# Merge to retrieval scores of the first three tiles, run inside the experts' block by the class of the later tiles

## The chip, the cores and the metric

The kernel runs on one core of a Trainium2 chip. Times are device microseconds (us) of one execution. Before the change three runs took 4403.72, 4414.4 and 4438.14 us; their median is 4414.4. The profile and the trace come from one further execution of 4422.59 us.

Names of engines: PE is TensorE (matmul; PEld is its weight load), DVE is VectorE, ACT is ScalarE, POOL is GpSimd, SP is SyncE, which here issues most loads. Transfers are done by 16 DMA engines.

## The reference

One layer of a streaming encoder for a prompt of 1024 tokens and 8 requests of 16 new tokens each, 1152 tokens in all, width 1024, float32. Two branches mix the tokens (forgetting attention, and an mLSTM matrix memory), both are projected, gated and merged, and a retrieval over 16384 single-neuron experts (PEER) follows.

```python
def trunk_layer(x, c, token_mix, ...):
    sh1, sc1, gt1, sh2, sc2, gt2 = jnp.split((jax.nn.silu(c) @ w_mod + b_mod)[:, None, :], 6, axis=-1)
    h = rms_norm(x) * g_norm1 * (1.0 + sc1) + sh1
    z = h @ w_in + b_in
    aq, ak, av, af, bq, bk, bv, bi, bf, bo, ga, gb = jnp.split(z, _split_points(), axis=-1)
    ...
    ha, hb, state = token_mix(qa, ka, va, lfa, qb, kb, vb, ib, lfb)
    hb = (rms_norm(hb) * g_hb).reshape(bsz, L, B_WIDTH).astype(x.dtype) * jax.nn.sigmoid(bo)
    merged = jax.nn.sigmoid(ga) * (ha @ w_pa) + jax.nn.sigmoid(gb) * (hb @ w_pb)
    x = x + gt1 * (merged @ w_o)
    h2 = rms_norm(x) * g_norm2 * (1.0 + sc2) + sh2
    y = peer(h2.reshape(bsz * L, D_MODEL), w_pq, sub_keys, expert_u, expert_v).reshape(bsz, L, D_MODEL)
    return x + gt2 * y, state

def peer(x, w_pq, sub_keys, expert_u, expert_v):
        q = (xi @ w_pq).reshape(P_BLOCK, P_HEADS, 2, P_HALF)
        s = jnp.einsum('thpd,hpkd->thpk', q, sub_keys).astype(jnp.float32)
        sv, si = lax.top_k(s, P_TOPK)
        ...
        act = jax.nn.gelu(jnp.einsum('thkd,td->thk', expert_u[eidx], xi).astype(jnp.float32), approximate=False)
        return jnp.einsum('thk,thkd->td', (g * act).astype(xi.dtype), expert_v[eidx])
```

From `merged` to `s` is what the change moves, for the first 384 tokens.

## The kernel before

**Tiling.** The 1152 tokens are nine tiles of 128. Three tiles make a chunk of 384 columns (TC). Activations are kept transposed, features on the 128 partitions: hT is the normalised input, eight blocks of 128 features by 1152 columns; branchT takes the residual x1. The first chunk (tiles 0 to 2) is computed ahead by blocks of the program, the other two inside the last block.

**Order of the program.** Each `nc.Block()` is a set of five instruction streams, one for each engine, that all end before the next block starts. In order stand the modulation, the first norm, projections, attention and mLSTM of the first chunk (phase_mlstm_rows, L719, computes the mLSTM's row statistics), and then for that chunk:

- phase_merge (L1051): four blocks of the output gate bo and eight pairs of merge gates with the two branch projections, each gate block eight matmuls of 128x128 by 384 and each branch block four. Two weight buffers, loaded by SP. DVE forms `mergedT`.
- phase_out (L1152): eight blocks of the output projection, x1 = x + gate * result into branchT.
- phase_norm (L298): RMS norm, shift and scale of x1 into hT (h2), in two halves of four feature blocks.
- phase_turn (L1199): transposes x1, h2 and the gate of the second residual (g2) to rows, tile by tile, and stores them to memory (x1_rows, h2_rows, g2_rows; g2 for each of the nine tiles). Three units of x1, three of h2 and two of gates; POOL widens the gates with copies first (L1223, L1225).
- phase_retrieval_scores (L1267): for each of eight heads a query of eight matmuls, and scores against two sets of 128 keys, stored to score_rows.
- phase_experts (L2649): all the rest, from about 962 us on.

**The experts' block.** It works through 48 units, a unit being one head of one of the six tiles in ORDER (0, 1, 2, 6, 7, 8). For a unit DVE chooses (`choose`: best of the sums of scores, indices), POOL gathers 16 expert rows of u for each token, DVE forms dot products, ACT the GELU, POOL gathers 16 rows of v, and DVE sums them up. The three tiles of DENSE (3, 4, 5) multiply all experts on PE instead, at the end of the block. Between the units each engine does pieces of the work on the later chunks, at places written out in lists ("beats"): the class Project (their input projections; L1421 is what SP loads at its start), Later (their attention and mLSTM), Streams, and Rest (L2169). Rest does for chunks 1 and 2 what phase_merge to phase_retrieval_scores do for chunk 0, in methods for each engine (tensor, scalar_merge, vector_out, sync_score and so on), with three weight buffers in `side`. It takes tile sums into hT, writes the rows of x1 and the scores, and of chunk 2 alone the rows of h2, since chunk 1 is dense.

**What sets the order.** Nothing schedules: each engine runs its own program in the order of the code, and semaphores hold it. SP and ACT issue DMAs in program order too. On SP a load that waits for a buffer holds all loads behind it. On DVE the first `choose` comes first, and then a function `dots` that takes turns between dot products, pieces of choosing and beats.

## Time and profile before

| stage of the profiled execution | from, us | to, us | PE busy | DVE busy | granted clock | GB/s |
|---|---|---|---|---|---|---|
| opening gates bo of the merge, with the block's start | 648 | 677 | 22.64 | 2.23 | 0.87 | 108 |
| merge, pairs of gates and branches | 677 | 802 | 123.78 | 13.18 | 1.00 | 93 |
| output projection | 802 | 853 | 43.54 | 5.16 | 0.93 | 113 |
| norm | 853 | 871 | 5.43 | 6.54 | 0.79 | 0 |
| turn to rows and stores | 871 | 903 | 10.29 | 4.90 | 0.61 | 306 |
| queries and scores | 903 | 956 | 51.94 | 7.16 | 0.95 | 107 |
| start of the experts' block, first choice | 956 | 977 | 6.60 | 8.67 | 0.59 | 244 |
| first dot products, projection | 977 | 1042 | 35.93 | 46.45 | 0.76 | 317 |
| dense tiles | 2870 | 4300 | 1299.19 | 1249.38 | 0.96 | 405 |
| profiled execution, span of the trace | | 4420.7 | 3411.9 | 3112.0 | 0.87 | 278 |
| profiled execution, its own time | | 4422.59 | | | | |
| median of three runs | | 4414.4 | | | | |

How to read it: a stage is a stretch of the span, counted from its start, and "busy" is how long the engine worked in it. The granted clock is what the throttle gave TensorE, as a share of full speed (1.00 is 2.4 GHz, 0.50 is 1.2). The span of the trace is 1.9 us shorter than the execution's own time.

In the rows below, a row of a timeline has the start in us, the duration in us of a run of like instructions, the engine (SPq, ACTq: an engine that issues a DMA), the line of the kernel, the operation with its output <- inputs, the shape, and the number of instructions. In brackets stands how long the engine was idle before, and what released it. Names beginning with `in_` are inputs of the kernel.

### The profile page before, as it was taken

What the parts mean: (1) busy time and instruction counts of PE and PEld (TensorE: products, weight loads), DVE (VectorE), ACT (ScalarE), POOL (GpSimd) and SP (SyncE); (2) the same over time, 40 slices, a digit from 0 to 9 for tenths busy, and PEclk for the clock granted to TensorE, in tenths of its full rate; (3) what the DMA queues carried; (4) which work ended last, traced back from release to release, by engine and by line L of the source; (5) the groups of instructions that cost most, each with busy time, mean ns of one, the idle gap of its engine ahead of it and who ended that gap; (6) DMA issues with size and microseconds to landing.
All of it is one profiled execution on the core that took longest, in us unless ns stands there. A gap on an engine that the chain in (4) does not pass through costs nothing.

```text
span 4420.7 us, 37034 instructions
## 1 busy us (share of the span) xinstructions
PE 3411.9 (77%) x11284; PEld 1999.8 (45%) x11284; DVE 3112.0 (70%) x6072; ACT 779.3 (18%) x1337; POOL 1813.0 (41%) x1566
## 2 busy tenths in 40 slices
PE   5766859766787579774789666898999899889980
PEld 2434445444535445453455455454444444444430
DVE  1143131127788888887679889788888888898896
ACT  1141020103203311232111244110000000000000
POOL 0000000015565556722123412466666666666664
PEclk8877979987899789895899877899999999999995
DMA  6201113268898899975667756899999999999996
GB/s 273 72 23 53 39 48 104 96 223 323 331 328 283 277 338 388 356 238 185 207 232 265 251 169 184 327 409 409 407 409 396 407 409 396 409 392 409 409 401 244
DMA packets 458430, 1228.92 MB, mean 278 GB/s; under 512 B 41380, under 2 KB 186420, under 8 KB 456188
## 3 DMA queue, kind: packets, MB, share of 16 engines
q0 software_dynamic: 221184, 805.40, 48.4%
q1 hardware_dynamic: 130048, 211.41, 13.9%
q10 hardware_dynamic: 107024, 210.04, 12.7%
q8 instruction: 79, 1.29, 0.1%
q14 instruction: 95, 0.78, 0.1%
HBM read 1159.91 MB, written 66.79 MB: 277 GB/s over the span
## 4 chain that ended last, share of the span: by engine, by line
DVE 27%; DMA 19%; PE 16%; issue 9%; POOL 4%; ACT 2%; SPq 1%; ACTq 0%; DVEq 0%; POOLq 0%
DMA expert_rows<-in_expert_u,expert_index 10%; DVE expert_rows L3090 9%; PE ps_all L2268 5%; POOL expert_rows L2866 4%; DMA expert_rows<-in_expert_v,expert_index 3%; DVE acc L3108 3%; PE ps_all L1480 2%; DVE keep L2540 2%; PE ps_all L2291 1%; DMA hT<-in_w_blk 1%; PE ps_all L1730 1%; PE ps_all L1693 1%; PE ps_all L1468 1%; PE ps_all L1696 1%; PE ps_all L2567 1%
## 5 line engine op out<-in xcount | busy, mean ns | idle before, releaser
L2866 POOL DMA_INDIRECT expert_rows<-in_expert_v,expert_index x768 | 918.6, 1196 | 788.1 <-DVE dots L3090 464.0
L2866 POOL DMA_INDIRECT expert_rows<-in_expert_u,expert_index x768 | 885.7, 1153 | 834.3 <-DVE acc L3108 416.4
L3108 DVE SCALAR_TENSOR_TENSOR acc<-expert_rows,weights,acc 128x1024 f32<-128x1024 f32 x756 | 943.2, 1287 | 122.8 <-DMA expert_rows<-in_expert_v,expert_index 119.6
L3090 DVE CUSTOM_DVE_ANT_0 expert_rows<-expert_rows,h_rows_sb 128x1024 f32<-128x1024 f32 x768 | 916.6, 1222 | 76.6 <-DMA expert_rows<-in_expert_u,expert_index 68.0
L2587 PE MATMUL ps_all<-branchT,side 128*128 128x512 f32 x1536 | 734.5, 631 | 133.6 <-DVE side L2552 132.5
L2578 PE MATMUL ps_all<-hT,branchT 128*128 128x384 f32 x2048 | 683.0, 487 | 14.1 <-DMA branchT<-in_expert_uT 14.1
L2587 PEld LDWEIGHTS ps_all<-branchT,side 128*128 128x128 f32 x1536 | 304.8, 202 | 524.4 <-issue 340.1
L2578 PEld LDWEIGHTS ps_all<-hT,branchT 128*128 128x128 f32 x2048 | 390.0, 190 | 313.0 <-issue 75.7
L2268 PE MATMUL ps_all<-hT,side 128*128 128x384 f32 x1152 | 396.0, 502 | 42.0 <-ACT hT L2349 18.5
L2268 PEld LDWEIGHTS ps_all<-hT,side 128*128 128x128 f32 x1152 | 224.1, 196 | 201.9 <-ACT hT L2349 19.1
L2567 PE MATMUL ps_all<-keep 128*128 128x128 f32 x768 | 151.9, 371 | 80.2 <-DVE keep L2540 55.6
L2522 ACT ACTIVATE side<-ps_all 128x384 f32<-128x384 f32 x128 | 60.2, 489 | 760.5 <-PE ps_all L2578 760.2
L1468 PE MATMUL ps_all<-hT 128*128 128x320 f32 x512 | 157.7, 472 | 47.2 <-DMA hT<-in_w_blk 47.2
L2567 PEld LDWEIGHTS ps_all<-keep 128*128 128x128 f32 x768 | 138.3, 271 | 94.0 <-DVE keep L2540 88.2
L2936 ACT ACTIVATE gelu<-dots 128x16 f32<-128x16 f32 x48 | 10.3, 215 | 834.8 <-DVE dots L3090 829.9
L1468 PEld LDWEIGHTS ps_all<-hT 128*128 128x128 f32 x512 | 106.3, 209 | 97.9 <-DMA hT<-in_w_blk 51.2
L620 POOL COPY sel_pair<-keep 128x256 f32 x4 | 1.6, 399 | 348.9 <-POOLq L68 279.2
L2492 ACT ACTIVATE branchT<-ps_all 128x512 f32<-128x512 f32 x96 | 102.2, 1065 | 124.5 <-PE ps_all L2567 124.4
L2540 DVE TENSOR_TENSOR keep<-keep,iota 128x1024 f32<-128x1024 f32 x96 | 117.0, 1219 | 9.6 <-ACT keep L2483 9.6
L1093 PE MATMUL ps_gate<-hT,w_gate_ring 128*128 128x384 f32 x320 | 107.6, 492 | 7.7 <-DMA w_gate_ring<-in_w_blk 5.9
L1223 POOL COPY gate_tiles<-modT 128x1024 f32<-128x1024 f32 x1 | 1.0, 1042 | 270.6 <-POOLq L300 270.6
L904 POOL COPY sel_head<-keep 128x128 f32 x4 | 1.5, 375 | 244.3 <-POOLq L68 174.8
(416 smaller groups left out, 4195.6 us busy)
## 6 DMA issues: line engine op xcount, KB each, us to landing
branchT<-in_expert_uT ACTq DMA_DIRECT2D x128, 512.0 KB, 7.1
branchT<-in_expert_vj ACTq DMA_DIRECT2D x128, 512.0 KB, 9.4
w_mod_ring<-in_w_mod SPq DMA_DIRECT2D x12, 2048.0 KB, 17.2
gate_rows<-branchT ACTq DMA_DIRECT2D x12, 2048.0 KB, 10.4
keep<-gate_rows ACTq DMA_DIRECT2D x32, 768.0 KB, 12.4
side<-in_w_blk SPq DMA_DIRECT2D x40, 512.0 KB, 6.4
expert_rows<-in_expert_u,expert_index POOLq DMA_INDIRECT x768, 15.2
expert_rows<-in_expert_v,expert_index POOLq DMA_INDIRECT x768, 10.4
```

What stands on the lines that cost most here:

```text
L1093: mm = pe.matmul(ps_g[:, j, c, 0:TC], w[:, j, k, :], hT[:, k, c * TC:(c + 1) * TC], start=(k == 0), stop=(k == KD - 1))
L1468: mm = pe.matmul(ps[:, 2 * (n % 2) + c, 0:self.HALF], self.w[n % 3][:, k, :], hT[:, k, TC + c * self.HALF:TC + (c + 1) * self.HALF], start ...
L1480: mm = pe.matmul(ps[:, 6 + n % 2, :], hT[:, k, TC + t * P:TC + (t + 1) * P], self.wr[r % 2][:, k, :], start=(k == 0), stop=(k == KD - 1))
L2268: mm = pe.matmul(ps[:, n % 4, 0:TC], self.w[:, n % WEIGHTS, k, :], src(k), start=(k == 0), stop=(k == KD - 1))
L2492: act.activation(self.stage[:, u % 2, :, 4 * at:4 * at + 4].rearrange("p j t -> p t j"), self.ps[:, b % 4, :].rearrange("p (t j) -> p t j" ...
L2540: dve.tensor_tensor(own, self.dT[:, d, 0:2, t:t + 4].unsqueeze(3).to_broadcast([P, 2, 4, PK]), self.iota[:, :, :].unsqueeze(2).to_broadcas ...
L2567: mm = pe.matmul(ps[:, b % 4, n * PK:(n + 1) * PK], self.one[b % 4][:, 0, n, :], self.one[b % 4][:, 1, n, :], start=True, stop=True)
L2578: mm = pe.matmul(ps[:, e % 2, 0:TC], self.uT[:, e % 4, k, :], self.h2T[:, k, :], start=(k == 0), stop=(k == KD - 1))
L2587: mm = pe.matmul(ps[:, 2 + 2 * d + c, :], self.W[:, e % 4, d * P:(d + 1) * P], self.vj[:, e % 4, c * 512:(c + 1) * 512], start=(e == 0), s ...
L2866: pool.indirect_dma_start(rows[:, r % ROWS, :], None, io[table], bass.IndirectOffsetOnAxis(ap=eidx[:, q % 3, k:k + 1], axis=0)).then_inc(r ...
L3090: dve.tensor_tensor_reduce(rows[:, r % ROWS, :], rows[:, r % ROWS, :], h2[:, :], 1.0, 0.0, ALU.mult, ALU.add, dot[:, j, k:k + 1]).then_inc ...
L3108: dve.scalar_tensor_tensor(own, rows[:, r % ROWS, :], wgt[:, j, k:k + 1], own, ALU.mult, ALU.add).then_inc(row_used, 1)
```

## The change

The five functions phase_norm, phase_merge, phase_out, phase_turn and phase_retrieval_scores are deleted with their blocks. In their place `rest[0]`, a third object of the class Rest for chunk 0, runs as the first thing in the experts' block on every engine, and without interleaving: DVE, ACT and PE do its methods one after another before their first beat. Where Rest for the later chunks writes the merged result over hT, that of chunk 0 writes it into the buffer of the expert rows, which is not in use yet (`apart`).

What else differs for chunk 0: three weight buffers instead of two; PE takes h2's transposes ahead of the queries and those of x1 behind the scores; the norm is done in one piece and not in halves; ACT issues the stores of rows and scores. On SP the 2 MB of row weights that the later projection wants (`sync_wr(0)`) come ahead of rest[0]'s loads, since their buffer is free; the first rows of h2 and the first two scores are loaded between query weights, behind waits for the stores of these rows; the projection's first weights go into hT when all of PE's main matmuls of chunk 0 are done, its second row weights (into `side`) when all scores are computed, and its biases (into branchT) when all rows are stored. The totals by which a later object counts its semaphores on are now methods (`totals`, `until`) and no constant.

The rows of the gate g2 move to phase_mlstm_rows: POOL copies (nine), 16 transposes by PE, two copies by ACT and two stores, of 512 KB each, instead of one store for each of the nine tiles. Ones that DVE set at the start of the projection are set later.

```diff
+            for n in range(2):
+                sp.wait_ge(gate_copied, n + 1)
+                sp.dma_start(g2_rows[n], gate_row[:, n, :]).then_inc(gate_stored, 16)
...
+        @block.gpsimd
+        def _(pool):
+            pool.tensor_copy(gate[:, 0], modT[:, MOD_GATE2:MOD_GATE2 + KD, 0:1].to_broadcast([P, KD, P])).then_inc(gate_built, 1)
+            for b in range(NB):
+                pool.tensor_copy(gate[:, 1, :, b * LS:(b + 1) * LS],
+                                 modT[:, MOD_GATE2:MOD_GATE2 + KD, 1 + b:2 + b].to_broadcast([P, KD, LS])).then_inc(gate_built, 1)
...
+                for k in range(KD):
+                    mm = pe.transpose(ps_gate[:, n, k * P:(k + 1) * P], gate[:, n, k, :], consts_ident)
+                mm.then_inc(gate_turned, 1)
...
+                act.wait_ge(gate_turned, n + 1)
+                act.activation(gate_row[:, n, :], ps_gate[:, n, :], ACT.Copy).then_inc(gate_copied, 1)
...
-def phase_merge(nc, io, hT, haT, hbT, mT):
...
-    def sync_start(self, sp):
+    def sync_start(self, sp, first):
+        sp.wait_ge(first.s.main_psum, first.past["main_psum"] + first.GROUPS)
         self.sync_w(sp, 0)
         self.sync_w(sp, 1)
+        sp.wait_ge(first.s.s_psum, first.past["s_psum"] + PH)
+        self.sync_wr(sp, 1)
+
+    def sync_bias(self, sp, first):
+        first.rows_done(sp, first.units)
         for r in range(3):
             sp.dma_start(self.br[r], self.io["b_row"][r:r + 1, :].to_broadcast([P, 512]).rearrange("p (h d) -> p h d", h=BH)
                          ).then_inc(self.br_loaded, 16)
-        self.sync_wr(sp, 0)
...
         if n == 0:
+            for j in range(2):
+                dve.memset(self.row[j][:, :, BD:V1], 1.0).then_inc(self.preset, 1)
             dve.wait_ge(self.br_loaded, 48)
             dve.wait_ge(self.preset, 3)
...
+        self.merged = merged
...
-        self.h2_units = FIRST if self.streams else 0
+        self.h2_units = 0 if self.tiles[0] in DENSE else FIRST
...
+    def totals(self):
...
-            main(OUT + b, lambda k: hT[:, k, 0:TC])
+            main(OUT + b, lambda k: self.merged[:, k, :])
...
-        dve.tensor_tensor(self.hT[:, b, 0:TC], self.sg[:, 2 * b % 4, :], self.sg[:, (2 * b + 1) % 4, :], ALU.add).then_inc(self.s.merged, 1)
+        dve.tensor_tensor(self.merged[:, b, :], self.sg[:, 2 * b % 4, :], self.sg[:, (2 * b + 1) % 4, :], ALU.add).then_inc(self.s.merged, 1)
...
+        apart = rows[:, 0:FIRST, :].rearrange("p r d -> p (r d)").rearrange("p (k t) -> p k t", k=KD)
+        rest = [Rest(io, signals[1], 0, *towards, apart)]
+        for c in (1, 2):
+            rest.append(Rest(io, signals[1], c, *towards, hT[:, :, 0:TC], earlier=rest[-1]))
...
+            rest[0].tensor(pe)
             project.tensor(pe)
...
-            load_h2(0)
-            for q in range(2):
-                load_scores(q)
-            project.sync_start(sp)
+            project.sync_wr(sp, 0)
+            for b in range(4):
+                rest[0].sync_bo(sp, b, None)
+            for b in range(KD):
+                rest[0].sync_merge(sp, b)
+            for b in range(KD):
+                rest[0].sync_out(sp, b)
+            for b in range(PH):
+                rest[0].sync_score(sp, b)
+                if b == 2:
+                    load_h2(0)
+                if b in (3, 4):
+                    load_scores(b - 3)
+            project.sync_start(sp, rest[0])
             load_scores(2)
+            project.sync_bias(sp, rest[0])
...
+            act.wait_ge(bb_loaded, 16)
+            for b in range(4):
+                rest[0].scalar_sigmoid(act, b, BLK_BO + b)
+            for b in range(KD):
+                rest[0].scalar_merge(act, b)
+            rest[0].scalar_norm(act)
+            for b in range(PH):
+                rest[0].scalar_score(act, b)
+            rest[0].scalar_end(act)
             weigh(0)
...
+            for b in range(4):
+                rest[0].vector_bo(dve, b)
+            for b in range(KD):
+                for _ in rest[0].vector_merge(dve, b):
+                    pass
+            for b in range(KD):
+                rest[0].vector_out(dve, b)
+            for _ in rest[0].vector_norm(dve):
+                pass
             project.vector_start(dve)
             dve.wait_ge(iota_loaded, 16)
             for _ in choose(0):
...
-        first = ExitStack()
-        mT = Mem(nc, first).sb("mergedT", [P, KD, TC])
-        phase_merge(nc, io, hT, haT, hbT, mT)
-        phase_out(nc, io, mT, modT, branchT)
-        first.close()
-        phase_norm(nc, branchT, hT, ones, A2, modT, MOD_SHIFT2)
-        phase_turn(nc, branchT, hT, modT, ident, x1_rows, h2_rows, g2_rows)
-        phase_retrieval_scores(nc, io, hT, score_rows)
         phase_experts(nc, io, keep, gqk, (masks, negF, rows, cols, states, (q_rows, qk_b, kb_rows, vb_rows)), (streams_q, streams_f), hT, branchT, modT, A2, ident, ones, score_rows, x1_rows, h2_rows, g2_rows, gate_rows)
```

SP at the start of the experts' block, before. `side` and `hT` are large buffers on the chip; `in_w_blk` and `in_w_row` are the input projection's weights by column blocks and by rows:

```order
L2825 DMA iota<-in_iota 128x16
L2826 DMA iota<-in_iota 128x256
L2827 DMA b_blocks<-in_b_blk 128x36
L2761 DMA h_rows_sb<-h_rows 128x1024
L2747 DMA scores<-score_rows 128x256 x2
L1398 DMA hT<-in_w_blk 128x8x128 x2
L1425 DMA branchT<-in_b_row 128x4x128 x3
L1403 DMA branchT<-in_w_row 128x8x512
L1403 DMA side<-in_w_row 128x4096
```

The same start of the block on SP after the change, where rest[0] begins behind the row weights:

```order
L2518 DMA iota<-in_iota 128x16
L2519 DMA iota<-in_iota 128x256
L2520 DMA b_blocks<-in_b_blk 128x36
L1078 DMA branchT<-in_w_row 128x8x512
L1904 DMA side<-in_w_blk 128x1024 x6
L1911 DMA side<-in_w_paT 128x512
L1911 DMA side<-in_w_pbT 128x512
```

The 2 MB into branchT, third from the end of the rows of before, now stand ahead of the first gate weights; these are six 512 KB loads into three buffers, so that the fourth waits for PE.

SP further on after the change, from the keys of the scores to the biases. `h_rows` and `score_rows` are what rest[0] has stored:

```order
L1944 DMA side<-in_sub_keysT 128x1024
L1904 DMA side<-in_w_pqT 128x1024 x3
L2455 DMA h_rows_sb<-h_rows 128x1024
L1904 DMA side<-in_w_pqT 128x1024
L2442 DMA scores<-score_rows 128x256
L1904 DMA side<-in_w_pqT 128x1024
L2442 DMA scores<-score_rows 128x256
L1904 DMA side<-in_w_pqT 128x1024
L1073 DMA hT<-in_w_blk 128x8x128 x2
L1078 DMA side<-in_w_row 128x4096
L2442 DMA scores<-score_rows 128x256
L1106 DMA branchT<-in_b_row 128x4x128 x3
```

The load of h2's rows and those of the first two scores, which stood behind all of the scores' block, now stand between the query weights. Two query weights stand ahead of these rows already, so the weight ahead of the first scores is the sixth.

PE before, from the turn to the first projection. ps_turn, ps_query and ps_scores are accumulators; the two lines of query and scores are a loop that is passed four times:

```order
L1236 MATMUL ps_turn<-consts,branchT 128x128 x24
L1236 MATMUL ps_turn<-consts,hT 128x128 x24
L1236 MATMUL ps_turn<-consts,gate_tiles 128x128 x16
L1201 UNCONDITIONAL_BRANCH
L1305 UNCONDITIONAL_BRANCH
L1307 UNCONDITIONAL_BRANCH
L1307 ISA
L1310 REGISTER_ALU
L1312 MATMUL ps_query<-hT,w_pq_ring 128x384 x16
L1315 REGISTER_ALU
L1321 MATMUL ps_scores<-head_keys,head_query 128x128 x12
```

PE after the change, from the output projection (whose input is in the expert rows' buffer) to the second head's scores:

```order
L1960 MATMUL ps_all<-expert_rows,side 128x384 x64
L1992 MATMUL ps_all<-side,consts 128x384 x8
L1970 MATMUL ps_all<-consts,hT 128x128 x24
L1960 MATMUL ps_all<-hT,side 128x384 x16
L2011 MATMUL ps_all<-side 128x128 x6
L1960 MATMUL ps_all<-hT,side 128x384 x8
L2011 MATMUL ps_all<-side 128x128 x6
```

The 24 transposes of x1 (`consts,branchT`) and the 16 of the gates no longer stand ahead of the first query; those of x1 follow the last scores, ahead of the projection, and those of the gates are in phase_mlstm_rows.

## Rows read from the trace of the kernel before

**Rows 1.** Busy time by engine in two stretches, the merge's and a later tile's.
```profile
677.00:802.00 125.00, 123.78 (x384) 72.58 (x382) 13.18 (x24) 9.30 (x16) 0.00 (x0) 1.00 0.29 93
...
1604.00:1700.00 96.00, 95.64 (x297) 56.42 (x298) 82.83 (x149) 12.71 (x19) 66.56 (x53) 1.00 1.02 406
```

**Rows 2.** Timeline, mLSTM's end to the merge's end: start, duration, engine, line, operation.
```profile
648.84 11.02 SPq L1080 DMA_DIRECT2D w_gate_ring<-in_w_blk  x3
...
652.49 22.32 PE L1093 MATMUL ps_gate<-hT,w_gate_ring 128*128 128x384 f32 x64 [5.88 <-DMA w_gate_ring<-in_w_blk]
...
801.66 0.56 DVE L1148 TENSOR_TENSOR mergedT<-mergedT,gated 128x384 f32 x1
```

**Rows 3.** Timeline, output projection to scores.
```profile
808.34 43.54 PE L1182 MATMUL ps_o_proj<-mergedT,w_o_ring 128*128 128x384 f32 x128 [7.56 <-DMA w_o_ring<-in_w_oT]
...
852.15 0.62 DVE L1192 SCALAR_TENSOR_TENSOR branchT<-ps_o_proj,modT,branchT 128x384 f32 x1 [4.54 <-PE ps_o_proj L1182]
...
865.87 4.89 ACT L323 ACTIVATE hT<-hT,modT,A 128x384 f32<-128x384 f32 x8 [4.41 <-DVE hT L342]
...
902.81 13.12 PE L1312 MATMUL ps_query<-hT,w_pq_ring 128*128 128x384 f32 x32 [21.47 <-DMA w_pq_ring<-in_w_pqT]
...
953.01 1.93 PE L1321 MATMUL ps_scores<-head_keys,head_query 64*128 64x128 f32 x24
```

**Rows 4.** Timeline, the experts' block begins: first choice, projection, first inverse root.
```profile
967.63 0.29 DVE L2957 MAX8 half_best<-scores 128x8 f32<-128x128 f32 x1 [5.57 <-DMA scores<-score_rows]
...
970.40 20.37 PE L1468 MATMUL ps_all<-hT 128*128 128x320 f32 x64 [15.46 <-DMA hT<-in_w_blk]
...
1017.30 0.77 ACT L1493 ACTIVATE side<-ps_all,b_blocks 128x640 f32<-128x640 f32 x1
...
1018.89 2.50 PE L1458 MATMUL ps_all<-side,keep 128*128 128x320 f32 x4 [28.13 <-ACT side L1499]
...
1023.71 0.74 ACT L1509 ACTIVATE side<-side 128x640 f32<-128x640 f32 x1
...
1041.34 0.90 DVE L1522 SCALAR_TENSOR_TENSOR side<-side,gqk 128x640 f32<-128x640 f32 x1
```

**Rows 5.** DMA issues: count, KB each, median us from issue to landing.
```profile
w_rowsB<-in_w_row ACTq DMA_DIRECT2D x2, 2048.0 KB, 9.3
...
score_rows<-side ACTq DMA_DIRECT2D x16, 384.0 KB, 8.5
...
score_rows<-score_ring ACTq DMA_DIRECT2D x8, 384.0 KB, 2.8
```

**Rows 6.** Timeline, the class at later tiles: norm, turn, queries.
```profile
2444.15 0.94 ACT L2343 ACTIVATE side<-branchT 128x384 f32<-128x384 f32 x2 [0.49 <-DVE branchT L2422]
...
2453.52 0.56 DVE L2428 TENSOR_SCALAR side<-ps_all 128x384 f32<-128x384 f32 x1 [4.34 <-PE ps_all L2300]
...
2455.19 2.54 DVE L2431 RECIPROCAL side<-side 128x384 f32<-128x384 f32 x1
...
2459.95 3.35 DVE L2434 TENSOR_TENSOR hT<-branchT,side 128x3072 f32<-128x3072 f32 x1
...
2469.07 5.35 PE L2278 MATMUL ps_all<-consts,hT 128*128 128x128 f32 x24 [15.66 <-DVE hT L2446]
...
2474.22 5.56 PE L2268 MATMUL ps_all<-hT,side 128*128 128x384 f32 x16
...
1811.08 12.96 PE L2268 MATMUL ps_all<-hT,side 128*128 128x384 f32 x32 [18.46 <-ACT hT L2349]
...
1825.17 5.43 PE L2268 MATMUL ps_all<-hT,side 128*128 128x384 f32 x16
...
1866.50 1.75 PE L2319 MATMUL ps_all<-side 64*128 64x128 f32 x12 [1.96 <-ACT side L2373]
```

**Rows 7.** Timeline, the scan of the mLSTM rows, and the gate copies.
```profile
388.75 2.55 DVE L774 TENSOR_TENSOR_SCAN row_M<-row_d 4x1152 f32<-4x1152 f32 x1
...
872.30 1.95 POOL L1225 COPY gate_tiles<-modT 128x128 f32<-128x128 f32 x8
```

More of the change, by code:

```diff
@@ L716, in _, with phase_mlstm_rows @@
             dve.wait_ge(out_taken, 4 * U)
-def phase_mlstm_rows(nc, io, gates, lf, rows, cols):
+def phase_mlstm_rows(nc, io, gates, lf, rows, cols, modT, consts_ident, g2_rows):
     with ExitStack() as ctx:
@@ L803, in _ @@
         def _(act):
+            for n in range(2):
+                act.wait_ge(gate_turned, n + 1)
+                act.activation(gate_row[:, n, :], ps_gate[:, n, :], ACT.Copy).then_inc(gate_copied, 1)
             act.wait_ge(turned, 1)
@@ L1513, in vector_start @@
         dve.memset(self.eps[:, :], EPS).then_inc(self.preset, 1)
-        for j in range(2):
-            dve.memset(self.row[j][:, :, BD:V1], 1.0).then_inc(self.preset, 1)
     def vector_blk(self, dve, n):
@@ L2735, in _ @@
                     streams.tensor(pe)
-                rest[c].tensor(pe)
+                rest[c + 1].tensor(pe)
             dense.tensor(pe)
@@ L2791, in beat @@
                 kind, c = kind
-                L, R = later[c], rest[c]
+                L, R = later[c], rest[c + 1]
                 if kind == "attend":
@@ L2800, in beat @@
                         if c:
-                            rest[0].rows_done(sp, rest[0].units)
+                            rest[1].rows_done(sp, rest[1].units)
                         L.sync_head(sp, 0)
@@ L2901, in beat @@
                 kind, c = kind
-                L, R = later[c], rest[c]
+                L, R = later[c], rest[c + 1]
                 if kind == "attend":
@@ L3043, in beats @@
                     kind, c = kind
-                    L, R = later[c], rest[c]
+                    L, R = later[c], rest[c + 1]
                     if kind == "blank":
@@ L3215, in build @@
         mem = ExitStack(); b = Mem(nc, mem)
-        phase_mlstm_rows(nc, io, gates, lf, rows, cols)
+        phase_mlstm_rows(nc, io, gates, lf, rows, cols, modT, ident, g2_rows)
         qkb = b.sb("qkbT", [P, 8, TN])
```

381 lines of the change are left out of this document (41 added, 340 removed).

## Prediction

> **What bounds the kernel now.** I read the busy shares by slice first. PE and DVE take turns up to about a fifth of the span, and only from there on are both near full and the DMA engines loaded. Next I read the table of stretches and the timelines of PE, DVE, ACT and SP from the end of the mLSTM to the first expert units. Up to 968 us the program is a row of blocks, one after another, and the experts' block, which fills the rest of the span of 4420.7 us, starts only when the last of them is over. The stretch that the change rewrites runs from the first weight load of the merge at 648.84 to the first choice of experts on DVE at 967.63 [rows 2, 4]. In it one thing works at a time. From 677 to 802 PE is busy 123.78 of 125 us at a granted clock of 1.00, DVE 13 us [rows 1]. Between its pieces PE stands still: 6.1 us from the merge's last DVE operation (802.22) to the first output matmul (808.34), 18 us for the norm (852.77 to 870.76), and 32.05 us from there to the first query matmul at 902.81 [rows 2, 3]. Scores end at 954.94, and 12.7 us later DVE takes up the first scores [rows 3, 4].
>
> So an early microsecond in this stretch is worth a microsecond, as long as the experts' block then moves as a whole. What starts its clockwork is told by rows 4. PE begins its projection at 970.40, does two blocks in 20.37 us and then idles 28.13 us, for an eviction by ACT that stands behind the first GELU. ACT begins evicting at 1017.30 and has finished the first block's inverse root at 1024.45. DVE multiplies with it only at 1041.34, where its program places it among the dot products. So DVE's program, thus the first choice, sets the pace here, and PE has slack.
>
> **The change, part by part.** I follow the new program on the old time axis.
>
> *Entry.* SP now issues three small loads (about 1.3 us), then 2 MB of row weights for the later projection, and only behind them the merge's first weight. A 512 KB load with nothing ahead lands 3.65 us after its issue (648.84 to 652.49) [rows 2]; a 2 MB load takes 9.3 us [rows 5]. If the first weight isn't held up, PE starts at 653.9; if it stands fully behind, at 662.5. I take 659, nearer to the second, since both are on one queue: 6.5 us late.
>
> *Merge and output projection.* The same matmuls: 149.7 us from the first matmul to the last sum on DVE (652.49 to 802.22) [rows 2]. Weights now have three buffers instead of two, and the class ran its 8-and-4 pattern at clock 1.00 later, 95.64 busy of 96 us under a full DMA [rows 1]. So 808.7. The 6.1 us of a new block and its first load go, for that weight is already there; the x columns (192 KB) are loaded during the first output block. With 44.4 us (808.34 to 852.77) [rows 3], the norm begins at 853.1. The row weights have eaten what the block boundary gave.
>
> *Norm.* It was done in halves, 18.0 us. The class does eight squares alternating with sums, 2444.15 to 2453.52, 9.4 us; mean, root and inverse to 2457.73, 4.2; one multiply of 3.35 [rows 6]; eight affine steps, 4.9 [rows 3]. That is 21.9 us, a loss of 3.9: 875.0.
>
> *What leaves the path.* The eight transposed units, the nine stores of gate rows behind them and two block boundaries made the 32.05 us to the first query matmul. Now three h2 units are turned first, and PE's turn plus first query took 10.7 us (2469.07 to 2479.78) [rows 6], so that query ends at 885.7 and began at about 880.2, 22.6 us earlier than 902.81. The x1 units go behind the scores. Gate rows move into the mLSTM's row phase: nine POOL copies (eight took 1.95 us), 16 transposes, two ACT copies, two stores. DVE scans there until 391.30 and is what PE and ACT wait for [rows 7]. I cost this at nothing; without that cover it would be at most some 5 us. The extra score and h2 stores that went to an unused tile fall away too: nothing beyond the boundaries already counted.
>
> *First choice.* Before, all eight heads had to be scored and stored. Now SP loads head 0's scores behind the weight that waits for the third query. A query in a run of them takes 5.43 us (57.2 us for eight heads, 1811.08 to 1868.25) [rows 6]; the second and the third, with head 0's scores of at most 1.75 between them, make some 12: 897.7. The store of head 0 (2.8 us [rows 5]) is over by then. SP's issue and a load of some 4 us bring DVE to 902.5, against 967.63: **65.1 us earlier**. Queued on SP behind these waits are later query weights, three buffers ahead.
>
> *What PE and ACT do meanwhile.* Scores end at 880.2 + 57.2 = 937.4. Then the last store, three x1 units with two row buffers and PE's wait for the third: before, the gap to the projection was 15.5 us (954.94 to 970.40); I take 13 to 20, so PE starts its projection at 950 to 957, only 13 to 20 us earlier than before. From 953.5, two blocks (20.4 us) and some 5 us of sums and of ACT's logarithm and exponential (part of the 7.15 us that it took from 1017.30 to 1024.45) put the first inverse root at 979. DVE's place for it would be 1041.34 - 65.1 = 976.2. So DVE waits about 3 us: 62.5 remain. ACT's evictions start about 53 us earlier, which the 17 us between 1024.45 and 1041.34 absorb.
>
> The Trainium skill ("DMA: Bandwidth & Descriptors", section "Issuing engines are not separate DMA queues") says that transfers started by any engine share the same 16 DMA engines and interleave. The trace agrees: the score store takes 2.8 us where nothing gathers and 8.5 us beside the gathers [rows 5]. This speaks against the change, since gathers now begin while heads are still being scored, and it is the second rival below.
>
> *Sum.* Own time of the profiled execution 4422.6 (span 4420.7, 1.9 around it). 4422.6 - 62.5 = 4360. The median of the runs shown is 4414.4, 8.2 lower. I put **4356**.
>
> **Rivals.**
> *First: only PE's earlier start counts.* If the projection's ring of PE, ACT, stores and weight loads, not DVE, set the pace from the start, the gain is PE's 13 to 20 us: 4406. Against it stands PE's idle 28.13 us [rows 4]; for it, that this idleness has to be just large enough.
> *Second: the wait moves to the last stores.* Scores and x1 rows leave beside the new gathers. With 8.5 us in place of 2.8 for each of three stores in line, ACT is held 17 us longer, the first inverse root comes at 996 and the lead falls to 45: 4378.
> *Third: the change doesn't do what it says,* and the first scores reach DVE only when all heads are scored, because SP, which loads them, is held by other waits until then. The first choice would start at 937.4 + 2.8 + 4 = 944, a lead of 24: 4399. For it: SP works its list in order, and every entry ahead carries a wait for PE. Against it: only the weight that waits for the third query stands ahead.
> *Fourth, slower: PE's clock.* PE's work in the stretch is 123.8 + 43.5 + 57.2 + 22.3 for the opening gates = 247 us [rows 1, 2, 3, 6], nearly all at the upper level, 2.4 GHz. At 1.2 GHz it would add 247 and give 4607. It decides from 62.5 us of such work on, a quarter of it. For it: after gaps PE is slow, the turn's 24 transposes took 5.35 us and one query 5.56 [rows 6]. Against it: 677 to 802 and 1604 to 1700 are at 1.00 with the same waits [rows 1]. The Trainium skill ("TensorE: Matmul & The Clock Gate", section "Why this matters for your kernels") says that idle gaps between bursts throw PE back to the lower level; by that rule only the starts of pieces are slow, as the trace has it. I keep it small.
>
> **How the numbers follow.** Forecast 0.62 (4338 to 4376: first weight 5 us either way, norm down to 18 or up to 26, store and load path 6 either way, projection ring some 10). Second rival 0.16 (4372 to 4390). First and third 0.14 (4395 to 4422). A larger gain, if the row weights cost nothing and boundaries more, 0.03. Slower by the fourth or a queue that I overlook, 0.05. The range from 4330 to 4402 leaves out about 2 in 10. One per cent is 44 us, about what a measurement can tell from no change. Faster than that: the forecast, two thirds of the second rival and the larger gain, 0.75; within 1%: 0.20; slower: 0.05.
>
> **What would show it.** In the new profile: PE's first gate matmul near 659; the merge at the 7.74 us of now for each gate block with its branch (123.78 / 16); the first query near 880; the first best-of-eight on DVE near 902 while PE still scores heads; the projection near 953; the first inverse root multiplied near 979; and everything from there to the end some 62 us earlier. I am wrong if DVE starts early and then waits long at that multiply or for the projection's rows (first and second rival), if the stretch of merge shows a granted clock under 1.00, or if a later stage takes longer than it did.

## Result and the profile after

| | median, us | runs | ratio to the kernel before, 95% interval |
|---|---|---|---|
| kernel before | 4413.73 | 4 | |
| changed kernel | 4364.02 | 4 | 0.988 [0.9862, 0.9899] |
| the changed kernel again, in the rounds of the experiments | 4366.22 | 4 | 0.9884 [0.9869, 0.9899] |

The change makes the kernel faster by 49.7 us of the median, 1.2%. The forecast was 4356, a gain of 58. The profiled execution took 4371.27 us, its span 4369.4, which is 51.3 shorter than the 4420.7 of before.

Not all of a difference between two single executions belongs to the change. The first load of the block that holds the merge goes out at 648.15 in the trace of before [rows 2] and at 645.22 after. TensorE's granted clock in the first 100 us, where no line was changed, differs as well, 0.81 and 0.86. So stages are compared below from that first load on. From there to the end it is 3772.5 us before and 3724.2 after, 48.3 less.

These rows are the timeline of the changed kernel from that load to the merge's end (start, duration, engine, line, operation, count, idle time before it). They answer to [rows 2]:

```profile
645.22 0.33 SPq L2518 DMA_DIRECT2D iota<-in_iota  x1
...
646.54 0.67 SPq L1078 DMA_DIRECT2D branchT<-in_w_row  x1
647.25 18.08 SPq L1904 DMA_DIRECT2D side<-in_w_blk  x4
...
656.51 13.95 PE L1960 MATMUL ps_all<-hT,side 128*128 128x384 f32 x33 [12.82 <-DMA side<-in_w_blk]
...
806.52 0.56 DVE L2096 TENSOR_TENSOR expert_rows<-side 128x384 f32<-128x384 f32 x1
807.14 41.55 PE L1960 MATMUL ps_all<-expert_rows,side 128*128 128x384 f32 x128 [1.31 <-DVE expert_rows L2096]
```

The first matmul comes 11.3 us after the block's first load, against 4.3 before: the 2 MB of row weights (646.54) stand ahead of the gate weight. At 807.14 the output projection follows the last sum at once, where a block boundary stood [rows 3]. The busy table by stretch (columns as in [rows 1]) shows the merge as it was, 123.74 of 125 us at clock 1.00:

```profile
677.00:802.00 125.00, 123.74 (x384) 72.69 (x383) 12.83 (x23) 9.30 (x16) 0.00 (x0) 1.00 0.31 104
```

Then the norm, the turn of h2, the first choice and the projection, in the timeline of after ([rows 3] and the start of [rows 4]):

```profile
848.72 0.62 DVE L2106 SCALAR_TENSOR_TENSOR branchT<-ps_all,modT,side 128x384 f32<-128x384 f32 x1 [4.54 <-PE ps_all L1960]
...
863.39 4.89 ACT L2041 ACTIVATE hT<-hT,modT,A 128x384 f32<-128x384 f32 x8 [6.01 <-DVE hT L2126]
...
868.33 5.38 PE L1970 MATMUL ps_all<-consts,hT 128*128 128x128 f32 x24 [12.19 <-ACT hT L2041]
873.50 10.88 PE L1960 MATMUL ps_all<-hT,side 128*128 128x384 f32 x32
...
894.96 0.29 DVE L2668 MAX8 half_best<-scores 128x8 f32<-128x128 f32 x1 [31.60 <-DMA scores<-score_rows]
...
945.76 19.27 PE L1147 MATMUL ps_all<-hT 128*128 128x320 f32 x64 [6.53 <-ACT side L2051]
```

DVE chooses at 894.96, while PE still scores heads (the last scores run at 926.83). That is 249.7 us after the block's first load, against 319.5 before (967.63 [rows 4]): a lead of 69.8 us. PE's projection starts 300.5 after it, against 322.3: 21.7 earlier. DVE's start has thus gained 48 us more than PE's, and the next rows show where part of that goes:

```profile
970.83 0.88 DVE L1199 SCALAR_TENSOR_TENSOR side<-side,gqk 128x640 f32<-128x640 f32 x1 [4.39 <-ACT side L1188]
...
984.20 11.91 PE L1147 MATMUL ps_all<-hT 128*128 128x320 f32 x32 [18.08 <-DMA hT<-in_w_blk]
...
1001.90 0.88 DVE L1199 SCALAR_TENSOR_TENSOR side<-side,gqk 128x640 f32<-128x640 f32 x1 [21.80 <-ACT side L1188]
```

The first inverse root is multiplied after a wait of 4.39 us. The second comes 31.1 us behind it. Before it came 13.45 behind, as these rows of the trace of before show, with SP's issue of the third and fourth weight and PE's third block:

```profile
1002.66 1.27 SPq L1398 DMA_DIRECT2D hT<-in_w_blk  x2
...
1021.19 10.18 PE L1468 MATMUL ps_all<-hT 128*128 128x320 f32 x32
...
1054.79 0.88 DVE L1522 SCALAR_TENSOR_TENSOR side<-side,gqk 128x640 f32<-128x640 f32 x1 [4.16 <-ACT side L1509]
```

After the change, PE stands 18.08 us for the third weight block of the projection, and DVE, which needs what follows from it, 21.80. Why that weight is late is told by the chain of work from the last scores to it (start, duration, what), in the trace of after:

```profile
929.03 7.09 DMA score_rows<-side
...
937.25 7.36 DMA x_rows<-side
...
945.74 6.98 DMA x_rows<-side
...
952.78 0.39 SPq L1106
...
954.37 4.67 SPq L2442
959.09 25.07 DMA hT<-in_w_blk
984.20 11.91 PE ps_all L1147 x32
```

On SP the third weight stands behind the biases (L1106) and a load of scores (L2442), and the biases wait for x1's rows, which ACT stores behind the scores. The stores run beside the gathers. So the weight goes out at 959.09, and it takes 25.07 us to land. In the trace of before the same 512 KB, issued at 1002.66, took 6.4 to 7.2. The gathers alone don't make the difference: two of x1's stores, of 512 KB too, landed beside them in 7.36 and 6.98 us. The waits of SP from 850 to 1010, and those of ACT from 900 to 1000 (engine, line, what it waited for: us in total, times, longest) put the stores at 20 us on either:

```profile
SPq L2059 <- DMA x_rows<-side: 19.6, 1, 19.6
```

```profile
ACT side L2070 <- PE ps_all L2011: 20.1, 5, 4.7
ACT side L2051 <- DMA score_rows<-side: 7.2, 1, 7.2
ACT L2586 <- DMA x_rows<-side: 7.1, 1, 7.1
ACT side L2051 <- DMA x_rows<-side: 6.0, 1, 6.0
```

This table follows the lead through the kernels' own milestones, each in us after the block's first load. A GELU row is the start of ACT's GELU of that expert unit (units are counted from 0); 48 of them are in each trace.

| milestone | before | after | lead |
|---|---|---|---|
| first choice (DVE) | 319.5 | 249.7 | 69.8 |
| first inverse root (DVE) | 393.2 | 325.6 | 67.6 |
| second inverse root (DVE) | 406.6 | 356.7 | 49.9 |
| GELU of unit 1 | 407.9 | 357.9 | 50.0 |
| GELU of unit 10 | 1008.3 | 953.1 | 55.2 |
| GELU of unit 20 | 2158.2 | 2103.9 | 54.3 |
| GELU of unit 47 | 3680.7 | 3627.0 | 53.7 |
| end of the span | 3772.5 | 3724.2 | 48.3 |

Between the first and the second inverse root 17.7 us are lost. All that comes later keeps the rest within some 6 us.

### The profile page after: what moved, and what is told of

Read it like the earlier page. It is cut to its first block, busy times and chain, and to the rows that moved or that the text cites. A ratio compares the mean times of both kernels' runs of the same rounds, so it can differ in the third digit from the quotient of the medians.

```text
span 4369.4 us, 36478 instructions
## 1 busy us (share of the span) xinstructions
PE 3400.2 (78%) x11284; PEld 1990.7 (46%) x11284; DVE 3099.9 (71%) x6059; ACT 790.8 (18%) x1362; POOL 1825.7 (42%) x1558
## 4 chain that ended last, share of the span: by engine, by line
DVE 26%; PE 22%; DMA 20%; issue 9%; POOL 4%; ACT 3%; SPq 1%; ACTq 0%; DVEq 0%; POOLq 0%
DMA expert_rows<-in_expert_u,expert_index 10%; PE ps_all L1960 10%; DVE expert_rows L2801 9%; POOL expert_rows L2570 4%; DMA expert_rows<-in_expert_v,expert_index 3%; DVE acc L2819 3%; PE ps_all L1159 2%; DVE keep L2232 2%; PE ps_all L1983 2%; DMA hT<-in_w_blk 2%; PE ps_all L1147 1%; PE ps_all L1409 1%; DMA x_rows<-side 1%; PE ps_all L1372 1%; DMA score_rows<-side 1%
## 5 line engine op out<-in xcount | busy, mean ns | idle before, releaser
L2270 PE MATMUL ps_all<-hT,branchT 128*128 128x384 f32 x2048 | 682.6, 487 | 13.7 <-DMA branchT<-in_expert_uT 13.7
L1960 PE MATMUL ps_all<-hT,side 128*128 128x384 f32 x1600 | 551.5, 502 | 57.2 <-ACT hT L2041 18.5
L2279 PEld LDWEIGHTS ps_all<-branchT,side 128*128 128x128 f32 x1536 | 304.6, 202 | 525.3 <-issue 340.4
L1960 PEld LDWEIGHTS ps_all<-hT,side 128*128 128x128 f32 x1600 | 311.5, 196 | 279.1 <-ACT hT L2041 19.1
L1983 PE MATMUL ps_all<-branchT,side 128*128 128x384 f32 x384 | 131.7, 486 | 0.0
L2093 DVE TENSOR_TENSOR side<-ps_all,side 128x384 f32<-128x384 f32 x48 | 26.6, 554 | 135.4 <-PE ps_all L1983 133.1
L1983 PEld LDWEIGHTS ps_all<-branchT,side 128*128 128x128 f32 x384 | 73.0, 190 | 50.9
## 6 DMA issues: line engine op xcount, KB each, us to landing
gate_rows<-branchT ACTq DMA_DIRECT2D x12, 2048.0 KB, 10.4
```

Source lines behind the costliest of these rows:

```text
L1960: mm = pe.matmul(ps[:, n % 4, 0:TC], self.w[:, n % WEIGHTS, k, :], src(k), start=(k == 0), stop=(k == KD - 1))
L1983: mm = pe.matmul(ps[:, 4 + m % 4, 0:TC], self.wp[:, m % 4, k, :], branchT[:, 4 * (m % 2) + k, self.cols], start=(k == 0), stop=(k == 3))
L2270: mm = pe.matmul(ps[:, e % 2, 0:TC], self.uT[:, e % 4, k, :], self.h2T[:, k, :], start=(k == 0), stop=(k == KD - 1))
L2279: mm = pe.matmul(ps[:, 2 + 2 * d + c, :], self.W[:, e % 4, d * P:(d + 1) * P], self.vj[:, e % 4, c * 512:(c + 1) * 512], start=(e == 0), s ...
```

## Experiments

Theory A after this reading: DVE's first choice sets the pace of the block's start, and about 18 us of its lead are lost to the late third weight. Against it stand two rivals. By one the lead of the choice buys nothing, and only PE's earlier start (21.7 us) and what else was shortened count. By the other the DMA engines are full, and a weight put ahead would only push gathers back. All medians and ratios are against the kernel before, run in the same rounds (its medians: 4419.04, 4420.73 and 4420.08 in the three sets).

| kernel | median, us | ratio, 95% interval | first choice | second inverse root | end |
|---|---|---|---|---|---|
| changed kernel again | 4366.22 | 0.9884 [0.9869, 0.9899] | 247.1 | 353.5 | 3715.8 |
| third weight early | 4350.74 | 0.9858 [0.9842, 0.9875] | 249.7 | 346.3 | 3705.2 |
| biases late | 4354.22 | 0.985 [0.9836, 0.9863] | 249.6 | 339.5 | 3704.1 |
| choice late | 4385.75 | 0.9924 [0.991, 0.9937] | 294.4 | 375.5 | 3736.7 |
| row weights late | 4352.05 | 0.9849 [0.9834, 0.9863] | 241.7 | 345.6 | 3702.0 |
| x1 first | 4359.01 | 0.9869 [0.9852, 0.9885] | 256.2 | 353.4 | 3713.7 |
| gate rows only | 4408.43 | 0.9971 [0.9962, 0.9981] | 309.8 | 395.4 | 3764.0 |
| three edits | 4347.66 | 0.9835 [0.9822, 0.9849] | 243.0 | 335.9 | 3702.9 |
| three edits again | 4346.50 | 0.9835 [0.9817, 0.9853] | 243.1 | 336.0 | 3691.4 |
| four edits | 4341.70 | 0.9812 [0.9793, 0.9831] | 249.6 | 334.0 | 3697.5 |

The last three columns are us after the block's first load in the profiled execution. The two profiles of the changed kernel end 8 us apart, so a difference of that size between the ends of two profiles tells nothing; medians and intervals decide.

The medians have a limit as well. The stretch ahead of the block, which no edit to the changed kernel touches, took 641.3 to 653.2 us in the profiles: 645.2 in both of the changed kernel, 651.1 and 653.2 with three edits, 643.7 with four. The difference is there by the scan of the mLSTM's rows (381.9 to 394.1), and TensorE's granted clock in the first 100 us runs from 0.79 to 0.88. A median holds that stretch too, so medians up to some 10 us apart don't tell by themselves which of two kernels has the faster block.

**The changed kernel again,** as the measure for the rest.

> The changed kernel once more, beside the three variants of it. 4364 us (4359 to 4371 before), about 50 us under the kernel before on this chip. Every theory expects this.

It took 4366.22, and again PE waits for the third weight, 15.68 us.

**The late weight, from two sides.** First the weight itself goes ahead:

```diff
         self.sync_w(sp, 1)
+        self.sync_w(sp, 2)
         sp.wait_ge(first.s.s_psum, first.past["s_psum"] + PH)
...
     def sync_blk(self, sp, n):
-        self.sync_w(sp, n + 2)
         if n >= 1:
+            self.sync_w(sp, n + 2)
             self.sync_blk_out(sp, n - 1)
```

> The changed kernel with the projection's third weight block loaded right behind the first two, ahead of the second row weights and of the biases. Theory A (that weight is late because SP holds it behind the biases, which wait for x1's stores): PE's idle 18.1 us ahead of the third block goes, the second inverse root is multiplied at 983 to 988 in place of 1001.9, and the time falls by 13 to 18 us, to 4346 to 4351. Theory B (the 16 DMA engines are full from 915 to 985, so 512 KB put ahead only push gathers back): the wait comes back at DVE's gathered rows, and the time stays within 4 us of the changed kernel, 4360 to 4368.

Measured 4350.74, 15.5 us under the changed kernel, as theory A has it. By the ratios it is 11.5 us, and the two intervals overlap at their ends. PE, DVE and ACT in its timeline:

```profile
965.43 8.78 PE L1148 MATMUL ps_all<-hT 128*128 128x320 f32 x32
...
981.08 11.52 PE L1148 MATMUL ps_all<-hT 128*128 128x320 f32 x32 [5.79 <-DMA hT<-in_w_blk]
```

```profile
970.30 0.89 DVE L1200 SCALAR_TENSOR_TENSOR side<-side,gqk 128x640 f32<-128x640 f32 x1 [5.61 <-ACT side L1189]
987.63 0.88 DVE L1200 SCALAR_TENSOR_TENSOR side<-side,gqk 128x640 f32<-128x640 f32 x1 [8.05 <-ACT side L1189]
```

```profile
981.88 0.79 ACT L1173 ACTIVATE side<-ps_all,b_blocks 128x640 f32<-128x640 f32 x1 [11.61 <-DMA q_rows<-side]
```

The third block runs at 965.43 without a wait. The second inverse root still waits 8.05 us, now for another store: ACT takes the third block's result only at 981.88, when the store of q rows that SP issued at 971.22 has landed. The fourth weight, still behind the biases, is late as well (5.79), but its block starts at 981.08 and ends after that root. DVE's longest wait for gathered rows between 940 and 1000 is 9.2 us, against 7.6: the price in gathers is there, and it is small.

Then the wait goes, and the weight stays in its place:

```diff
             load_scores(2)
-            project.sync_bias(sp, rest[0])
...
                 if kind == "block":
+                    if n == 3:
+                        project.sync_bias(sp, rest[0])
                     project.sync_blk(sp, n)
```

> The changed kernel with the load of the biases, and its wait for x1's stored rows, moved from ahead of SP's loop to the projection's fourth block. Theory A (SP's wait of 19.6 us for x1's stores holds the third weight): that weight goes out at 927 to 935 in place of 959, PE's idle 18.1 us goes, and the time falls by 13 to 18 us, to 4346 to 4351. Theory B (DMA engines full): within 4 us of the changed kernel.

Measured 4354.22, 12 us under the changed kernel, with intervals that stand apart, and 3 us short of theory A's range. The weight goes out at 931.18 (the row holds two issues, the second at 954.4), and the second inverse root follows the first at the distance of before, 13.7 us:

```profile
931.18 23.77 SPq L1073 DMA_DIRECT2D hT<-in_w_blk  x2
```

```profile
968.77 0.89 DVE L1199 SCALAR_TENSOR_TENSOR side<-side,gqk 128x640 f32<-128x640 f32 x1 [2.79 <-ACT side L1188]
982.49 0.88 DVE L1199 SCALAR_TENSOR_TENSOR side<-side,gqk 128x640 f32<-128x640 f32 x1 [4.44 <-ACT side L1188]
```

Two edits that share only the early weight bring about the same. The rival of the full DMA engines falls as far as this wait goes.

**What the early choice is worth.** The first h2 rows and two scores are loaded only when all heads are scored:

```diff
             for b in range(PH):
                 rest[0].sync_score(sp, b)
-                if b == 2:
-                    load_h2(0)
-                if b in (3, 4):
-                    load_scores(b - 3)
             project.sync_start(sp, rest[0])
+            load_h2(0)
+            for q in range(2):
+                load_scores(q)
```

> The changed kernel with the first h2 rows and the first two scores loaded only when all eight heads are scored, as before the change. Theory A (the first choice on DVE sets the pace, and today it loses some 22 us again at the second inverse root): the first choice comes at about 936 in place of 895, 41 us later, of which the 18 to 22 us of that wait are free, so the time rises by 16 to 25 us, to 4380 to 4389. Rival (only PE's earlier start counts, the early choice buys nothing): within 4 us of the changed kernel, 4360 to 4368. If all of the lead counted: 41 more, 4405.

Measured 4385.75, 19.5 us over the changed kernel, inside what theory A gives and outside the rival's:

```profile
942.38 0.29 DVE L2667 MAX8 half_best<-scores 128x8 f32<-128x128 f32 x1 [77.76 <-DMA scores<-score_rows]
...
1010.35 0.90 DVE L1199 SCALAR_TENSOR_TENSOR side<-side,gqk 128x640 f32<-128x640 f32 x1
1023.56 0.88 DVE L1199 SCALAR_TENSOR_TENSOR side<-side,gqk 128x640 f32<-128x640 f32 x1 [3.92 <-ACT side L1188]
```

The choice is 44.7 us later than in the changed kernel, not the 41 of the expectation; its loads now also stand behind the 2 MB of row weights. At the first inverse root DVE no longer waits at all, at the second 3.92 in place of 21.80, and the lag that is left there is 18.9 us. So the early choice is worth some 20 us of the gain. Whether it is worth more where the weights keep up was not run.

**The row weights.**

```diff
-            project.sync_wr(sp, 0)
             for b in range(4):
                 rest[0].sync_bo(sp, b, None)
             for b in range(KD):
                 rest[0].sync_merge(sp, b)
+                if b == 1:
+                    project.sync_wr(sp, 0)
```

> The changed kernel with the 2 MB of row weights loaded after the second pair of merge gates in place of ahead of the first gate weight. Theory A (they hold the first gate weight back): PE's first gate matmul comes some 4.5 us after its load is issued in place of 9.3, with the stretch to the first choice 6 to 7 us shorter, and the time falls by as much, to 4358 to 4361 where the changed kernel takes 4366. Rival (the first weight is late for the block's start, not for the row weights): no change, 4364 to 4368.

```profile
647.69 0.33 SPq L2518 DMA_DIRECT2D iota<-in_iota  x1
...
652.58 22.84 PE L1960 MATMUL ps_all<-hT,side 128*128 128x384 f32 x64 [6.42 <-DMA side<-in_w_blk]
```

The first matmul comes 4.9 us after the block's first load in place of 11.3: 6.4 us, as expected. The time fell by more than the 6 to 7: 0.9849 against 0.9884 are 15 us, and the intervals stand apart. In the one profile the projection starts no earlier (299.4 us after the block's first load, against 300.5 and 299.3), and DVE waits 11.45 us at the first inverse root in place of 4.39 and 5.21: the 6.4 us of the entry don't reach that root. The second inverse root is 8 to 11 us earlier than in the two profiles of the changed kernel, since PE waits there 9.49 us for the weight in place of 15.68 and 18.08. The weight is issued at much the same place (312.4 us after the first load, against 313.9 and 312.5), but lands in 16.6 us in place of 25.1 and 23.4. Why, and where the rest comes from, wasn't tried.

**One part alone.** The kernel before, with nothing but the gate rows moved to phase_mlstm_rows as the change has it:

```diff
-        units += [(gate[:, 0], [g2_rows[t] for t in range(NPT)]), (gate[:, 1], [g2_rows[NPT]])]
...
-        phase_mlstm_rows(nc, io, gates, lf, rows, cols)
+        phase_mlstm_rows(nc, io, gates, lf, rows, cols, modT, ident, g2_rows)
```

> The kernel before with one part of the change alone: the rows of the gate g2 made and stored in the mLSTM's row phase, two stores in place of nine. Theory A (the sum's: the nine stores and the gate units are a part of the 32 us ahead of the first query, and hidden where they go): first query 12 to 15 us earlier, 4404 to 4407 where the kernel before takes 4419. Rival (the work in the row phase is not hidden there): 5 us of that come back, 4409 to 4412. If the gap were the block boundaries' alone: 4419.

```profile
870.33 5.36 PE L1250 MATMUL ps_turn<-consts,branchT 128*128 128x128 f32 x24 [10.94 <-PEq L300]
...
890.17 12.18 PE L1326 MATMUL ps_query<-hT,w_pq_ring 128*128 128x384 f32 x32 [11.47 <-DMA w_pq_ring<-in_w_pqT]
```

Measured 4408.43 against 4420.73, 12.3 us. From the first transpose to the first query it is 19.8 us; before it was 31.6 (from 871.24 to 902.81). The row phase, from DVE's first copy to its last, takes 20.2 us in place of 19.9, so the work is hidden there but for 0.3 us. About a quarter of the change's gain is this part (by the interval, 8 to 17 us). If this share and the some 20 us of the early choice add up, about 20 us are left, PE's earlier start among them, that no run takes by themselves.

**x1's rows first.** On PE and ACT the three x1 units go from behind the scores to ahead of the queries, where the kernel before has them; here PE's part:

```diff
         turn(hT, range(self.h2_units))
+        if first:
+            turn(branchT, range(self.h2_units, self.units))
...
-        turn(branchT, range(self.h2_units, self.units))
+        if not first:
+            turn(branchT, range(self.h2_units, self.units))
```

> The changed kernel with x1's rows turned and stored ahead of the queries, not behind the scores. Theory A (behind the scores these stores run beside the gathers and hold ACT for 20 us and SP for 20): the first choice comes 8 to 11 us later, but the projection starts some 7 us earlier and its third weight is issued 14 us earlier, so that the second inverse root falls near 990 in place of 1002: 4352 to 4358 where the changed kernel takes 4366. Rival (the first choice is all that counts): 8 to 11 us slower, 4374 to 4377.

Measured 4359.01, just above theory A's range. The ratio is 0.9869, and its interval overlaps that of the changed kernel, so these 7 us are no proof. The step that theory A gave failed: the third weight went out at 952.19, and PE still waited 16.15 us for it. The chain there:

```profile
938.87 0.39 SPq L1106
...
939.31 2.05 SPq L1106
...
941.41 5.42 SPq L1106
...
946.93 5.22 SPq L2449
...
952.19 27.32 DMA hT<-in_w_blk
```

Nothing is waited for here but the issue itself: the biases and one load of scores hold SP for 13 us. Being rid of the wait for the stores was not enough here, since issuing what stands ahead on SP took its place. The first choice came 6.4 to 9.0 us later than in the two profiles of the changed kernel, and the time did not rise: the rival by which the first choice is all that counts (4374 to 4377) falls. The edit moves the stores and the projection too, so what the later choice costs by itself is not shown.

**The edits together.** Third weight early, biases late, row weights late:

> The changed kernel with all of it: third weight block early, biases late, row weights late. The first two remove one wait, so they count once, 13 to 16 us; the row weights 6 to 7 more: 4343 to 4348 where the changed kernel takes 4366. If the DMA engines set the pace by now (they are full from 915 to 985), the 6 to 7 us are lost again in waits for gathered rows: 4350 to 4354.

Measured 4347.66. With x1's rows first as a fourth edit, and the three once more beside it:

> All three edits and x1's rows turned and stored ahead of the queries. Theory A (x1's stores beside the gathers cost mainly through the late weight that they held on SP; with weights and biases moved, nothing waits for them that is late): the first choice comes 9 us later and DVE's waits at the first inverse roots, about 9 us, take that up: within 4 us of all three. Rival 1 (the stores also hold ACT, and that still costs): 5 to 8 us faster than all three. Rival 2 (the first choice counts in full now): 7 to 10 us slower than all three.

> All three edits once more, beside all four: 4345 to 4351, some 70 us under the kernel before on the same chip.

The three edits took 4346.50, the four 4341.70, 4.8 us less, with intervals that overlap; rival 1 and theory A are not told apart, the less as the stretch ahead of the block took 7.4 and 9.6 us longer in the profiles of the three. By the medians all three edits together bring only 3 to 7 us more than one of them alone, less than their sum. How much of the sum is missing is not shown: in both profiles of the three edits the stretch ahead of the block was 5.8 to 8.0 us longer than in those of the changed kernel. At the second inverse root they stand 17.5 to 20.8 us ahead of the changed kernel, biases late alone 14.0 to 17.2. Both versions beat the changed kernel, the four edits by 0.7% with intervals that stand apart. DVE's first two multiplications with the inverse roots in the kernel with four edits:

```profile
964.72 0.90 DVE L1200 SCALAR_TENSOR_TENSOR side<-side,gqk 128x640 f32<-128x640 f32 x1
977.71 0.88 DVE L1200 SCALAR_TENSOR_TENSOR side<-side,gqk 128x640 f32<-128x640 f32 x1 [3.69 <-ACT side L1189]
```

At the first DVE does not wait, at the second 3.69 us.

## Why the prediction was right, and which term was off

The forecast, 4356 with its own range from 4338 to 4376, held, and in the main for the reason it gave: the choice moves as far as it said or further, and the block follows it, though not by as much as the forecast had. Step by step, from the block's first load:

- *Entry,* 6.5 us late: 6.95 (11.29 less 4.34). Row weights late shows that it is the row weights. (By its own terms the later bound in the working is 663.1, 648.84 + 1.3 + 9.3 + 3.65, and not 662.5; nothing hangs on it.)
- *Merge,* 149.7 us: 150.6, at clock 1.00. *Output projection,* 44.4: 42.2.
- *Norm,* 21.9: 18.9 (849.34 to 868.28). The eight squares and sums took 6.9 us and not the 9.4 that a later tile had shown; the rest was about as reckoned. Price of the whole norm against the halves: 0.9 us, and not 3.9.
- *Turn and first query,* 10.7: 10.6. *First query's end to first choice,* 16.8: 16.0.
- *First choice:* 254.3 was forecast (902.5), 249.7 came. *Projection:* 305.3 forecast, 300.5 came.
- *Gate rows at nothing:* 0.3 us by gate rows only.
- *First inverse root,* DVE waits 3: it waits 4.39.

What failed is the part on PE and ACT behind that. It ended the account at the first inverse root, at 62.5 us, and let the rest move as a whole. The 28.13 us for which PE had idled [rows 4] were taken for slack of the whole ring; but the third weight, which in the trace of before was there 11 us ahead of need (issued at 1002.66, landed 7.2 us later at the latest, taken up at 1021.19), had become the last to arrive. SP's list was read up to the first choice ("only the weight that waits for the third query stands ahead"), and not up to the projection's own loads. There the biases stand ahead of that weight, and they wait for x1's stores. The loss of lead behind the first choice, reckoned at some 3 us, is 19.9 by the second inverse root (69.8 to 49.9). That the total still came within 8 us of the forecast is in part luck. The first choice came 4.6 us earlier than reckoned, 3.0 of them by the norm, and that makes up for part of the loss. And the working ends at 4360 on the profiled execution, or 4352 on the median, and puts 4356 between them; on the spans the gain is 51.3 where 62.5 were reckoned.

The second rival, by which the stores beside the gathers hold ACT, had the right resource. The trace bears out the price, but not the place: ACT's three waits make 20.3 us, where the rival's three stores of 8.5 us make 25.5, 17 of them added by the change, and the first inverse root was hardly touched. The Trainium skill ("DMA: Bandwidth & Descriptors", section "Issuing engines are not separate DMA queues") says that transfers share the 16 DMA engines whoever issues them; the trace agrees, with a median of 8.5 us for a store of scores from 915 on, as in [rows 5]. The first rival fell with choice late, the third with the choice at 894.96.

The fourth fell with the clock: 1.00 in the merge. What it read as a sign of gaps, the 5.35 us of 24 transposes, is no sign of one: 16 transposes at 929.05, before which PE stood only 0.96 us, took 3.54 us, as much for each, at a granted clock of 0.52 (929 to 932.5), while the clock was 1.00 from 918 to 924. Of gaps the trace shows a smaller thing: behind the wait of 18.08 us the projection's third block takes 11.91 us on PE, at a granted clock of 0.74 (984 to 996; 0.50, the lower level, up to 988), and the next, without a wait, 8.78, at 1.00 (997 to 1006). The Trainium skill ("TensorE: Matmul & The Clock Gate", section "Why this matters for your kernels") says that gaps between bursts cost the upper level; these two rows agree.

What stays open: what an edit wins at the second inverse root of its one profile, and what the median shows at the end, don't go one to one (biases late 14.0 to 17.2 there and 12 at the end, third weight early 7.2 to 10.4 and 15.5, row weights late 7.8 to 11.0 and 15). No run was spent on the later units. Why the weight took 25 us to land and not 7 is open too.

## What to carry to other kernels

When a change lets one engine start earlier, follow every list on which the others still stand, up to the second time round of the loop that it starts: the load that was last because it was never needed soon is the one that becomes late. A load that waits for a store should not stand ahead of a weight on the same issuing engine, and a large transfer for later should not stand ahead of the first small one of a stage. Price a moved transfer by transfers of the same engine in the stretch that it lands in: here 25 us in place of 7, while stores of the same size issued by ACT took 7 there.

## What was not expected of the hardware

Issuing took long on SP. Between 915 and 985 the DMA engines' busy share is 0.9 or more in each of 40 slices of the changed kernel, and SP's issue of the projection's fourth weight took 10.90 us, that of a store of q rows 8.02, with nothing that the profile shows it waiting for. ACT's issue of a 512 KB store took 0.33:

```profile
945.74 0.33 ACTq L2054 DMA_DIRECT2D x_rows<-side  x1
960.43 10.90 SPq L1073 DMA_DIRECT2D hT<-in_w_blk  x1
971.74 8.02 SPq L1086 DMA_DIRECT2D q_rows<-side  x1
```

So full engines alone don't make an issue long. In the trace of before they are as full where SP issues the third and fourth weight (a share of 1.02 from 1000 to 1005), and each issue takes 0.56 to 0.66 us. What differs is what SP had issued just before: there its last large load had landed by 988, while here three loads of biases, one of scores and the third weight, all issued from 952.78 on, stood ahead, and the biases took 9.8 to 19.9 us to land. Whether this is the cause was not tried. On SP a load was thus late twice here: the fourth weight took 10.90 us to be issued and 28.8 to land.
